# Conditioning tiles of a two-block layer stack: where VectorE works them off

## The diff under test

Each layer's 24 tiles are split in 14 early ones and 10 late ones, with buffers and load semaphores of their own (nine early buffers, in regions that the attention uses only later; seven late ones as before). Nine early tiles run on VectorE right behind the squares of the convolution's centred output (`centred`), five behind the spreading of the query and key norms (`rstd_qk`); four late tiles run behind the first two group norms, and one behind each of the first six output tiles. SyncE issues the first nine early loads behind the weight loads n = 10 to 18, the other five behind n = 20 to 23; each of those five waits until VectorE has used the early buffer that it refills.

```diff
-ADA_SLOTS = 7
-ADA_BEFORE = 4
-ADA_AFTER = (3, 3, 3, 3, 3, 3, 2, 0)
-ADA_LATE = {N_OUT + WSLOTS + i: range(8 + 3 * i if i else ADA_SLOTS, min(NCOND, 11 + 3 * i)) for i in range(6)}
+ADA_EARLY = 14
+EARLY_SLOTS = 9
+LATE_SLOTS = 7
+ADA_CENTRED, ADA_SPREAD, ADA_GROUPED = range(0, 9), range(9, ADA_EARLY), range(ADA_EARLY, ADA_EARLY + 4)
+ADA_AFTER = (1, 1, 1, 1, 1, 1, 0, 0)
+ADA_LOADS = {10 + j: (j,) for j in range(EARLY_SLOTS)}
+ADA_LOADS.update({20: (9,), 21: (10,), 22: (11,), 23: (12, 13)})
...
+    pT_ = pT.rearrange("p a k t -> p (a k t)")
+    early = ada[0:1] + [v[:, i * D:(i + 1) * D] for v, n in ((pT_, 4), (probs_, 2), (qk_, 2)) for i in range(n)]
...
     def modulation_tile(dve, n):
 
-        dve.wait_ge(s(f"ada_loaded{n % ADA_SLOTS}"), 16 * (n // ADA_SLOTS + 1))
-        w_ = ada[n % ADA_SLOTS]
+        if n < ADA_EARLY:
+            dve.wait_ge(s(f"early_loaded{n % EARLY_SLOTS}"), 16 * (n // EARLY_SLOTS + 1))
+            w_ = early[n % EARLY_SLOTS]
+        else:
+            i = n - ADA_EARLY
+            dve.wait_ge(s(f"late_loaded{i % LATE_SLOTS}"), 16 * (i // LATE_SLOTS + 1))
+            w_ = ada[i % LATE_SLOTS]
         nc.vector.scalar_tensor_tensor(w_, w_, 1.0, cact, ALU.mult, ALU.mult, accum_out=cond[:, l, n:n + 1]).then_inc(s("ada_used"), 1)
...
+                def load_early(n):
+
+                    if n >= EARLY_SLOTS:
+                        sp.wait_ge(s("ada_used"), n - EARLY_SLOTS + 1)
+                    sp.dma_start(early[n % EARLY_SLOTS], d_ada[l, n]).then_inc(s(f"early_loaded{n % EARLY_SLOTS}"), 16)
+
+                def load_late(i):
+
+                    sp.wait_ge(s("ada_used"), ADA_EARLY + max(0, i - LATE_SLOTS + 1))
+                    sp.dma_start(ada[i % LATE_SLOTS], d_ada[l, ADA_EARLY + i]).then_inc(s(f"late_loaded{i % LATE_SLOTS}"), 16)
...
-                    if n in ADA_LATE:
-                        for j in ADA_LATE[n]:
-                            load_ada(j)
+                    for j in ADA_LOADS.get(n, ()):
+                        load_early(j)
+                    if n == N_OUT + WSLOTS:
+                        for i in range(LATE_SLOTS, NCOND - ADA_EARLY):
+                            load_late(i)
...
                 nc.vector.tensor_tensor(conv[:, 0], conv[:, 1], conv[:, 1], ALU.mult).then_inc(s("centred"), 1)
+                dve.wait_ge(s("cact_ready"), 1)
+                for n in ADA_CENTRED:
+                    modulation_tile(dve, n)
                 recip(small[:, 6:8], "root_conv", "rstd_conv")
...
                 last.then_inc(s("rstd_qk"), 1)
+                for n in ADA_SPREAD:
+                    modulation_tile(dve, n)
                 dve.wait_ge(s("spread_qk"), 1)
...
                 grouped((0, 3), "cat_ready")
+                for n in ADA_GROUPED:
+                    modulation_tile(dve, n)
...
                 grouped((2,), "cat_ready")
-                dve.wait_ge(s("cact_ready"), 1)
-                for n in range(ADA_BEFORE):
-                    modulation_tile(dve, n)
                 for m in range(KD):
                     dve.wait_ge(s("w_used"), N_OUT + m + 1)
                     nc.vector.tensor_tensor(xT[:, m], xT[:, m], nc_ps[4 + m % 4][:, 0:T], ALU.add).then_inc(s("out_added"), 1)
-                    for n in range(ADA_BEFORE + sum(ADA_AFTER[:m]), ADA_BEFORE + sum(ADA_AFTER[:m + 1])):
+                    for n in range(ADA_GROUPED[-1] + 1 + sum(ADA_AFTER[:m]), ADA_GROUPED[-1] + 1 + sum(ADA_AFTER[:m + 1])):
                         modulation_tile(dve, n)
```

More of the change, by code:

```diff
@@ L372, in _ @@
                         sp.dma_start(cact, d_c).then_inc(s("c_loaded"), 16)
-                    if n in ADA_LATE:
-                        for j in ADA_LATE[n]:
-                            load_ada(j)
+                    for j in ADA_LOADS.get(n, ()):
[3 more added lines that the diff above has]
+                            load_late(i)
                     if n == N_OUT + WSLOTS - 1:
                         for m in WQ_LATE:
-                            sp.dma_start(query_weights(m), d_wq[l, m]).then_inc(s("late_loaded"), 16)
-                        for j in range(ADA_SLOTS):
+                            sp.dma_start(query_weights(m), d_wq[l, m]).then_inc(s("late_query_loaded"), 16)
+                        for j in range(LATE_SLOTS):
                             if j == 3:
@@ L383, in _ @@
                                 sp.wait_ge(s("turned"), 12)
-                            load_ada(j)
+                            load_late(j)
                         sp.wait_ge(s("sum_diff"), 1)
@@ L590, in query_tile @@
                     elif m in WQ_LATE:
-                        pe.wait_ge(s("late_loaded"), 16 * len(WQ_LATE))
+                        pe.wait_ge(s("late_query_loaded"), 16 * len(WQ_LATE))
                     else:
```

## The computation

```python
def first_block(x, mem, ...):
    for l in range(DEPTH):
        xn = rmsnorm(x, norm_mix[l])
        proj = xn @ w_in[l]
        ...                       # y_pool, y_conv, y_diff, y_sc, y_mem
        cat = jnp.stack([y_pool, y_conv, y_diff, y_sc, y_mem], axis=2)
        cat = rmsnorm(cat, group_norm[l].reshape(N_GROUPS, GROUP_WIDTH)).reshape(b, s, MIX_WIDTH)
        x = x + cat @ w_out[l]
        x = x + peer_ffn(rmsnorm(x, norm_ffn[l]), peer_wq[l], peer_subkeys[l], peer_u[l], peer_v[l])
    return x

def second_block(x, c, ada_w, ada_b, ...):
    c_act = jax.nn.silu(c)
    for i in range(DEPTH):
        cond = c_act @ ada_w[i] + ada_b[i]      # 24 tiles of 128 rows per layer
        ...
```

## Baseline

| What | Value |
|---|---|
| time, median of 3 runs | 2160.97 us (2160.12 to 2163.58) |
| the profiled execution | 2157.27 us, span 2155.1 us |
| TensorE matmul busy | 1809.3 us (84%) |
| VectorE busy | 1348.1 us (63%) |
| one conditioning tile (48 in all) | 1224 ns, 57.4 us in all |
| issue to landing of a conditioning tile's load, median | 9.6 us |

### One profiled run, no edit

One profiled execution on the slowest core, in us unless ns is written; L12 is line 12 of the kernel. 1 busy time (PEld: TensorE's weight loads), 2 busy tenths in 40 slices (PEclk: granted clock), 3 DMA queues, 4 the chain that ended last, 5 costly groups with the idle time before them and its releaser, 6 DMA issues. The chain is left out here.

```text
span 2155.1 us, 22790 instructions
## 1 busy us (share of the span) xinstructions
PE 1809.3 (84%) x7412; PEld 1145.7 (53%) x7412; DVE 1348.1 (63%) x3105; ACT 844.2 (39%) x2337; POOL 675.5 (31%) x584
## 2 busy tenths in 40 slices
PE   7979887887787788798989788888778778899897
PEld 6958543343333232586764344343223248799797
DVE  6658857657657645584786756756755457375632
ACT  4361343343343343436134433434334347265230
POOL 5000454444454343320025444444444300000420
PEclk9999999999999999999999999899999999999998
DMA  6447899999999999544769999999999953343001
GB/s 242 140 159 273 326 421 421 422 421 421 421 422 421 421 422 421 214 138 176 271 259 418 421 421 421 421 421 422 421 422 421 422 215 133 123 164 117 1 1 49
DMA packets 107687, 660.93 MB, mean 307 GB/s; under 512 B 11952, under 2 KB 13360, under 8 KB 41648
## 3 DMA queue, kind: packets, MB, share of 16 engines
q0 software_dynamic: 73728, 536.90, 60.1%
q1 hardware_dynamic: 33840, 122.56, 15.9%
HBM read 658.37 MB, written 1.05 MB: 306 GB/s over the span
## 5 line engine op out<-in xcount | busy, mean ns | idle before, releaser
L636 PE MATMUL banks<-big 128*128 128x512 f32 x1680 | 807.6, 625 | 200.9 <-ACT big L866 200.4
L1197 DVE SCALAR_TENSOR_TENSOR big<-big 128x1024 bf16<-128x1024 f32 x420 | 509.5, 1225 | 390.2 <-DMA big<-in_experts,big 389.4
L942 POOL DMA_INDIRECT big<-in_experts,big x420 | 468.6, 1116 | 864.2 <-PE banks L636 529.7
L636 PEld LDWEIGHTS banks<-big 128*128 128x128 f32 x1680 | 316.2, 197 | 674.9 <-ACT big L866 351.5
L858 ACT ACTIVATE big<-big 128x1 f32<-128x1 f32 x512 | 101.8, 199 | 540.2 <-DVE big L1197 534.8
L866 ACT ACTIVATE big<-constants,big 128x128 f32<-128x128 f32 x512 | 205.6, 402 | 62.4 <-PE banks L636 16.8
L636 PE MATMUL banks<-expert_rows,big 128*128 128x512 f32 x368 | 173.4, 605 | 27.9 <-ACT big L866 27.9
L1197 DVE SCALAR_TENSOR_TENSOR big<-expert_rows,big 128x1024 bf16<-128x1024 f32 x92 | 112.0, 1225 | 78.8 <-DMA expert_rows<-in_experts,big 78.7
L862 ACT ACTIVATE big<-big 128x1 f32<-128x1 f32 x512 | 150.8, 294 | 17.6
L942 POOL DMA_INDIRECT expert_rows<-in_experts,big x92 | 109.2, 1187 | 125.0 <-PE banks L636 84.0
L1519 PE MATMUL banks<-x_parts,chunk_parts 128*128 128x256 f32 x1056 | 134.6, 288 | 4.6 <-DVE chunk_parts L1509 4.6
(11 more groups left out here) (366 smaller groups left out, 2209.6 us busy)
## 6 DMA issues: line engine op xcount, KB each, us to landing
big<-in_ada SPq DMA_DIRECT2D x48, 512.0 KB, 9.6
weight_ring<-in_w_in SPq DMA_DIRECT2D x40, 512.0 KB, 4.5
weight_ring<-in_gdn_in SPq DMA_DIRECT2D x32, 512.0 KB, 3.4
weight_ring<-in_w_out SPq DMA_DIRECT2D x16, 640.0 KB, 4.0
late_queries<-in_wq SPq DMA_DIRECT2D x16, 512.0 KB, 7.8
weight_ring<-in_lru_in SPq DMA_DIRECT2D x16, 512.0 KB, 4.1
big<-in_experts,big POOLq DMA_INDIRECT x420, 20.0
expert_rows<-in_wq SPq DMA_DIRECT2D x8, 512.0 KB, 6.1
```

The lines of the kernel that those rows point to most:

```text
L636: last = nc.tensor.matmul(sums_e[tt][:, c * 512:(c + 1) * 512], diag[:, v % NDIAG], rows_e[v % NBUF][:, D + c * 512:D + (c + 1) * 512], st ...
L942: nc.gpsimd.indirect_dma_start(rows_e[v % NBUF], None, d_e, bass.IndirectOffsetOnAxis(ap=expert[:, h, tt, a:a + 1], axis=0)).then_inc(arri ...
L1197: nc.vector.scalar_tensor_tensor(waste[:, v % 2], rows_e[v % NBUF][:, 0:D], 1.0, x_rows[:, tt], ALU.mult, ALU.mult, accum_out=dots[:, v:v ...
```

## Timing with the edit

Change in run time: +0.33%.

The changed kernel takes 2166.76 us (2164.32 to 2172.02) beside 2159.95 us for the kernel before on the same chips: ratio 1.0033, 95% interval [1.0024, 1.0042]. It is about 7 us slower, within the range and in the class that the prediction called likeliest (slower by over 0.2%). The profiled execution after has a span of 2162.2 us beside 2155.1 us.

A forecast was written before the change was run, and what follows sets the result against it. The prediction took TensorE's wait for weights held up in SyncE's load order as decisive. Stall 3.4 plus clock 0.8 less gain 1.1 us a layer, about 6 us in all, gave 2167 us, range 2162.5 to 2171.5.

The forecast's parts named there:

- the class that the prediction called likeliest: Whole kernel: slower by over 0.2%, chance 0.68; within 0.2% had 0.28, faster by over 0.2% had 0.04.
- What makes the change slower: SyncE's load order: weight load n = 21 stands behind the tenth conditioning load, which waits for VectorE's first early tile.
- The stall: Late projection: weights of n = 21 land at about 98 us, TensorE wants them at 94.7 us; about 3.4 us a layer.
- the next two weight loads: Late projection: loads n = 22 and 23 follow a tile apart and should come in time; no size given.
- the stall is passed on in full: From the late projection to the attention: TensorE has no slack, so all of the 3.4 us a layer counts.
- The clock behind the stall: TensorE behind the stall in the late projection: the clock may sag, for which 0.8 us was added.
- The gain at the output tiles: First query: TensorE's waits of 0.84 or 0.99 us and about 0.2 us vanish; worth about 1.1 us a layer.
- The sum: Whole kernel: (3.4 + 0.8 - 1.1) us a layer, about 6 us in all, giving 2167 us.
- the gaps hold the tiles: VectorE: nine tiles fill 10.3 of 12.5 idle us, four between group norms 4.6 of 5.43 us.
- The other side: Late projection: load lands in 3 us, clock holds, a later stage absorbs part of the stall; about 2162.5 us.

## Afterwards

### Why the prediction was right

**What makes the change slower.** It was said that the second load of the memory's keys and values would stand, in SyncE's order, behind a conditioning load that waits for VectorE's first early tile, and that TensorE would lack these weights. That is the main cause of the loss. TensorE stood idle for 3.33 and 3.41 us in the two layers until that load landed, at a place where it had not waited before: the load went out at 93.61 us, where before all four such loads were out by 84.8 us. With the five refilling loads issued behind the weights, and nothing else altered, the idle time was gone and the kernel took 2157.68 us beside 2160.95 us before (0.9979 [0.9969, 0.9990]), where the change as made stands at 1.0033 [1.0024, 1.0042]. With all five ahead of that weight load it took 2183.35 us.

**The stall: right in size.** 3.4 us a layer was predicted from the end of the first early tile (93.4 us) and a landing time of 4.6 us; the idle times were 3.33 and 3.41 us. Small errors cancel in this: the tile ended 0.2 us earlier, the landing took 4.50 us, and the 0.4 us between the end of the tile and the issue of the weight load was named but not added. It was also right that the next two weight loads, a tile apart, come in time, but with luck: the first of them landed 6.8 us after its issue, at about 101.6 us, where TensorE wanted it at 103.36 us, and at the full clock it would have wanted it some 1.8 us earlier. That the stall is passed on in full was right: with all five refilling loads ahead of the weights, idle time and slower tile add to 26.1 us more than with all five behind them, and 25.7 us were measured (some 4 us either way).

**The clock behind the stall: too small.** 0.8 us a layer was added for a clock that may sag, without a row to size it by. The projection tile behind the stall took 5.42 us in place of 3.64, so 1.78 us a layer: after 3.3 idle us the granted clock was at 0.50 to 0.57 for 3.5 us of it. The trace of the kernel before had such a row: behind a wait of 4.22 us in the attention, at 129.63 us, the clock was at 0.55, and four matmuls of 128x256 took 1.91 us where the next four took 1.03 us.

**The gain at the output tiles: too small as well.** 1.1 us a layer was taken from the two idle times ahead of the first query, 0.84 or 0.99 and about 0.2 us. From the start of this query to the first scores TensorE took 7.49 and 7.64 us before and 5.89 us after, so 1.60 and 1.75 us. The idle time alone misses that each wait also breaks the flow: the last four matmuls of the query came in two pairs of 0.49 us between waits, where all 16 flow through in 2.03 us. That is the other 0.53 us in each layer.

**The sum.** The terms should have read 3.4 + 1.8 - 1.7 us a layer, 7 us in all, beside the 6 us that were predicted and 6.81 us measured. The two sizes that were off have opposite signs and partly cancel, so the total was closer than its terms, and that much of it is luck. That the gaps hold the tiles was right: with the weights first, VectorE still had 2.20, 0.55 and 0.84 us to wait in layer 0 behind the three groups of tiles, so they held back no other engine there, and the kernel was within its interval of one whose output stage had been emptied with nothing put elsewhere (0.9981 [0.9969, 0.9993]).

**The other side.** A landing in 3 us with a steady clock and a partly absorbed stall, which would have brought the time to 2162.5 us, came in none of its parts: the load took 4.50 us, the clock fell, and the stall reached the end.

### What to carry to other kernels

When a load that waits for a buffer is put into a queue program, look at what is issued behind it: here every refill waited for VectorE, and weights whose slot had been free for some 9 us or more waited with it. Issue all loads that can go now first, and the waiting ones behind them; one moved line turned 7 us lost into 3 us gained. And to price a wait of TensorE, compare the whole stretch with one that runs through, not the idle time alone: here two short waits cost a broken flow besides (0.53 us), and a wait of 3.3 us a slower tile behind it (1.78 us).

### What was not expected of the hardware

The time from issue to landing of the same 512 KB load depended on what was issued just ahead: the memory's weights were usable 4.50 us after the issue behind one other load and 6.86 us behind five, and in the changed kernel the three such loads, issued in turn with conditioning loads, landed after 4.5, 6.8 and 8.2 us.

A stretch of the same TensorE instructions has two lengths. From the start of tile 22 to the spreading of the query and key norms, it took 15.93 us in layer 0 and 14.31 us in layer 1 before, and 14.31 and 15.94 us after. The granted clock fell there each time, and it stayed low about twice as long in the longer ones, while TensorE was hardly idle. Stretches of the kernel before, columns as above, layer 0 and then layer 1:

```profile
98.00:102.00 4.00, 4.00 (x37) 3.97 (x36) 0.00 (x0) 2.41 (x4) 0.00 (x0) 1.00 0.50 168
102.00:106.00 4.00, 4.00 (x35) 4.00 (x34) 0.17 (x1) 2.62 (x5) 0.00 (x0) 0.90 0.45 164
106.00:110.00 4.00, 4.00 (x20) 4.00 (x21) 1.66 (x5) 1.79 (x6) 0.00 (x0) 0.50 0.00 0
110.00:114.00 4.00, 3.67 (x24) 3.48 (x23) 0.89 (x3) 0.29 (x1) 0.00 (x0) 0.75 0.00 0
...
978.00:982.00 4.00, 4.00 (x38) 4.00 (x37) 0.17 (x1) 2.44 (x5) 0.00 (x0) 1.00 0.53 164
982.00:986.00 4.00, 4.00 (x22) 4.00 (x23) 2.55 (x7) 1.79 (x6) 0.00 (x0) 0.57 0.02 4
986.00:990.00 4.00, 3.54 (x32) 3.35 (x31) 0.00 (x0) 0.37 (x1) 0.00 (x0) 1.00 0.27 61
```

TensorE works on sums of one and of four columns there, from 101.8 to 107.1 us in layer 0 and from 977.6 to 982.0 us in layer 1. The clock fell at about 105.2 us, within them, and at about 982.3 us, right behind them. What makes it fall at one point or the other is not shown. Differences of 1.6 us between two single profiles in this stretch say nothing of the change; here they cancel between the layers.
